# Attention whose first exponentials are turned by transposes, with two tiles of look-ahead

**Profile.** One profiled execution on the slowest core, in us unless ns is written; L12 is line 12 of the kernel. 1 busy time (PEld: TensorE's weight loads), 2 busy tenths in 40 slices (PEclk: granted clock), 3 DMA queues, 4 the chain that ended last, 5 costly groups with the idle time before them and its releaser, 6 DMA issues. The chain is left out here.

```text
span 2228.5 us, 22766 instructions
## 1 busy us (share of the span) xinstructions
PE 1986.1 (89%) x8560; PEld 1085.5 (49%) x8560; DVE 813.3 (36%) x1573; ACT 400.1 (18%) x691; POOL 138.0 (6%) x139
## 2 busy tenths in 40 slices
PE   7999998798867999999999999999988888788782
PEld 4553335454434666666568776666463333233230
DVE  3426524422214455555645454232253111111015
ACT  2335531001003222222211102111110000000000
POOL 0001010222210000000000000000002111111000
PEclk9999998899987999999999999999979999899996
DMA  8402103799967111111012223222359999999982
GB/s 231 154 34 89 55 3 156 243 419 418 417 255 216 57 47 56 55 49 34 25 60 84 65 65 123 76 77 73 132 210 365 427 425 425 425 426 426 425 368 115
DMA packets 169279, 434.73 MB, mean 195 GB/s; under 512 B 25742, under 2 KB 129934, under 8 KB 143853
## 3 DMA queue, kind: packets, MB, share of 16 engines
q1 hardware_dynamic: 158212, 417.52, 49.3%
q0 software_dynamic: 10864, 16.08, 2.1%
q10 hardware_dynamic: 120, 0.03, 0.0%
HBM read 428.44 MB, written 24.74 MB: 203 GB/s over the span
## 5 line engine op out<-in xcount | busy, mean ns | idle before, releaser
L1464 PE MATMUL bank<-stream,work 128*64 128x256 f32 (+1 forms) x864 | 300.4, 505 | 44.5 <-DMA stream<-in_w 30.7
L1465 PE MATMUL bank<-stream,work 128*64 128x256 f32 (+1 forms) x864 | 300.5, 505 | 0.0
L1626 PE MATMUL bank<-hT,stream 128*128 128x512 f32 x512 | 232.5, 597 | 0.7 <-ACT hT L1006 0.7
L1568 DVE TENSOR_TENSOR work<-bank,work 64x512 f32<-64x512 f32 (+1 forms) x70 | 39.1, 559 | 420.7 <-ACT work L1523 404.8
L1464 PEld LDWEIGHTS bank<-stream,work 128*64 128x64 f32 x864 | 121.6, 143 | 132.8 <-issue 67.1
L1477 PE MATMUL bank<-stream,work 128*64 128x512 f32 x592 | 138.9, 616 | 27.4 <-DVE work L1571 27.4
L1465 PEld LDWEIGHTS bank<-stream,work 128*64 128x64 f32 x864 | 121.6, 142 | 83.6 <-issue 70.2
L1626 PEld LDWEIGHTS bank<-hT,stream 128*128 128x128 f32 x512 | 94.2, 192 | 100.5 <-issue 99.4
L1523 ACT ACTIVATE work<-bank 64x512 f32<-64x512 f32 (+1 forms) x70 | 34.1, 488 | 477.2 <-PE bank L1465 426.8
L1948 PE MATMUL bank<-stream 128*128 128x256 f32 x480 | 112.8, 383 | 3.3 <-ACT work L1975 3.3
L2232 PE MATMUL bank<-work,stream 128*128 128x512 f32 x256 | 112.5, 592 | 0.0
(11 more groups left out here) (407 smaller groups left out, 2815.9 us busy)
## 6 DMA issues: line engine op xcount, KB each, us to landing
stream<-in_w SPq DMA_DIRECT2D x72, 2048.0 KB, 26.2
work<-in_w SPq DMA_DIRECT2D x20, 2048.0 KB, 26.3
stream<-in_w_in SPq DMA_DIRECT2D x68, 512.0 KB, 4.2
stream<-in_w_gate SPq DMA_DIRECT2D x26, 1024.0 KB
stream<-in_w_up SPq DMA_DIRECT2D x26, 1024.0 KB
stream<-in_w_down SPq DMA_DIRECT2D x20, 1024.0 KB
hT<-in_w SPq DMA_DIRECT2D x10, 2048.0 KB
stream<-in_w_in SPq DMA_DIRECT2D x16, 1024.0 KB, 5.4
```

The source lines that it names most:

```text
L1464: pe.matmul(bank[2 + s][other:other + 64, 0:m.ff], tokens, m.wg[slot][:, k, :], start=k == 0, stop=k == KD - 1)
L1465: last = pe.matmul(bank[2 + s][mine:mine + 64, 0:m.ff], tokens, m.wu[slot][:, k, :], start=k == 0, stop=k == KD - 1)
L1568: dve.tensor_tensor(m.h[mine, :], bank[2 + s][mine, 0:m.ff], m.sg[mine, :], ALU.mult).then_inc(m.h_ready, 1)
L1626: last = pe.matmul(bank[4 + c % 2][:, :], w_hg[:, c, k, :], hT[:, k, :], start=k == 0, stop=k == KD - 1)
```

**Timings so far.**

| | before |
|---|---|
| time, median of 3 (lowest to highest) | 2229.51 us (2226.34 to 2231.87) |
| span of the profiled execution | 2228.5 us |
| TensorE matmul busy, whole span | 1986.1 us (89%) |
| VectorE busy | 813.3 us (36%) |
| ScalarE busy | 400.1 us (18%) |
| TensorE busy in 40 to 360 us | all 20-us stretches between 17.9 and 20.0 us |
| TensorE granted clock in 40 to 360 us | 1.00 |
| VectorE: scores + bias and maximum, 128x512 | 687 ns mean |
| ScalarE: copy of a 128x512 bank | 597 ns mean |

**Computes.**

```python
# branch A, for each dilation, then merged by softmax of lse
scores = einsum('bhrnqd,bhrnkd->bhrnqk', qblk, kb) * (dh ** -0.5)
scores = where(valid, scores + bias, NEG_INF)
m = max(scores, axis=-1, keepdims=True)
p = exp(scores - m)
l = sum(p, axis=-1, keepdims=True)
o = einsum('bhrnqk,bhrnkd->bhrnqd', p, vb) / l
lse = (m + log(l))[..., 0]
# branch B
sc = (einsum('bqhd,bkhd->bhqk', qn, k_nope) + einsum('bqhd,bkhd->bhqk', qr, k_r)) * scale
p = softmax(sc, axis=-1)
out = einsum('bhqk,bkhd->bqhd', p, v)
```

**Patch.** The tiles of `sc`, which hold the exponentials of the first scores, are now kept (three buffers a head in place of two) and each is turned by four 128x128 transposes a head into banks 2 and 3. ScalarE copies bank 2 into `PT`, VectorE bank 3. `turned_scores`, the second exponential, the reversed table, `rows` and `place_rows` (with the rows of ones and their memsets on GpSimd and VectorE) are gone. A turned tile has 128 queries and all 512 keys, so `values` now closes the sum over four key chunks for 128 queries in one call, by eight matmuls of 128 columns where it had two of 512. The first scores run two tiles ahead, over the pair's border. The sums are turned after the fourth tile, not after the third, and `spread_sums` stands further back. The bias table has two buffers, in a part of `stream` that `w_o` also uses, so `w_o` is loaded after the last table was used.

```diff
...
-        toep = stream[:, 6400:6400 + 2 * TOEP].rearrange("p (j n) -> p j n", j=2)
+        toep = [stream[:, a:a + 2 * TOEP].rearrange("p (j n) -> p j n", j=2) for a in (6400, 14336)]
...
-        toep_rev, at = cut(at, 2, TOEP)
...
-        sc, at = cut(at, 2, 2, SEQ)
+        sc, at = cut(at, 2, 3, SEQ)
...
-        def lse_row(p, j):
-
-            return (64 if j == 0 else 0) if is_a(p) else NOPE + ROPE
-
-        def st_rows(p, j):
-
-            return slice(0, P) if is_a(p) and j else slice(0, lse_row(p, j) + NT)
+        def ahead_of(p, i):
+
+            return (p, i + 2) if i < 2 else (p + 1, i - 2)
...
                         pe.wait_ge(q_roped, 2 * (p - PAIRS) + 2)
-                    if p:
-                        pe.wait_ge(row_ready, 2 * p)
                     if BUFFER[p] and not is_a(p):
-                        pe.wait_ge(shared, 2 * (p - PAIRS))
+                        pe.wait_ge(shared, p - PAIRS)
                 for j in range(2):
...
                               stop=True).then_inc(s_done, 1)
-
-            def rows(p):
-
-                pe.wait_ge(biased, 8 * p + 8)
-                for j in range(2):
-                    last = pe.transpose(bank[j][0:NT, 0:P], nmax[:, NT * j:NT * j + NT], ident[:, :])
-                last.then_inc(turned_rows, 1)
...
-            def turned_scores(p, i):
+            def turned_rows_of(p, i):
...
                 for j in range(2):
-                    if i == 0:
-                        pe.wait_ge(row_ready, 2 * p + j + 1)
+                    pe.wait_ge(exp_done, 2 * n + j + 1)
                     if n:
-                        pe.wait_ge(pt_ready, 2 * n - 1 + j)
-                    r = st_rows(p, j)
-                    pe.matmul(bank[2 + j][:, :], kbuf[BUFFER[p]][r, j, i * P:(i + 1) * P], qbuf[BUFFER[p]][r, j, :], start=True,
-                              stop=True).then_inc(st_done, 1)
+                        pe.wait_ge(pt_ready[j], n)
+                    for k in range(NT):
+                        last = pe.transpose(bank[2 + j][:, k * P:(k + 1) * P], sc[:, j, n % 3, k * P:(k + 1) * P], ident[:, :])
+                    last.then_inc(st_done, 1)
...
                         pe.wait_ge(vb_ready, NT)
-                pe.wait_ge(pt_ready, 2 * n + 2)
                 for j in range(2):
-                    col = (p % PAIRS) * P + j * A_DIM
-                    last = pe.matmul(bank[4][64 * j:64 * j + 64, :], (vA if is_a(p) else vB)[:, i, col:col + A_DIM],
-                                     PT[:, j, i % 2, :], start=i == 0, stop=i == NT - 1)
+                    pe.wait_ge(pt_ready[j], n + 1)
+                for k in range(NT):
+                    for j in range(2):
+                        col = (p % PAIRS) * P + j * A_DIM
+                        last = pe.matmul(bank[4][64 * j:64 * j + 64, i * P:(i + 1) * P],
+                                         (vA if is_a(p) else vB)[:, k, col:col + A_DIM],
+                                         PT[:, j, i % 2, k * P:(k + 1) * P], start=k == 0, stop=k == NT - 1)
                 last.then_inc(av_done, 1)
...
-            pe.wait_ge(table_ready, 4)
-            for i in range(NT):
+            pe.wait_ge(table_ready, 2)
+            for i in range(2):
...
-                project(1, min(i, 2), max(i - 2, 0), 1 if i < 2 else 2)
-            rows(0)
+                project(1, i)
...
-                    turned_scores(p, i)
+                    turned_rows_of(p, i)
...
-                    scores(p + 1, i)
+                    scores(*ahead_of(p, i))
+                    if p == 0 and i < 2:
+                        project(1, 2, i, 2)
...
                         sum_squares(0)
-                    if i == 2:
-                        sums(p)
-                spread_sums(p)
+                sums(p)
                 if p == 0:
                     project(2, 0)
+                    spread_sums(p)
                     values(p, NT - 1)
-                    rows(p + 1)
                     project(2, 1)
...
                     latents(1)
+                    spread_sums(p)
                     values(p, NT - 1)
-                    rows(p + 1)
                     latents(2)
...
                 elif p < LAST - 2:
-                    values(p, NT - 1)
                     for j in range(2):
                         up_queries(p + 3, j)
-                    rows(p + 1)
+                    values(p, NT - 1)
+                    spread_sums(p)
                 elif p == LAST - 2:
-                    values(p, NT - 1)
                     pe.wait_ge(w_o_in, 16)
...
                     out_project(0, 0, 0)
-                    rows(p + 1)
+                    values(p, NT - 1)
+                    spread_sums(p)
                 else:
+                    out_project(0, 1, 0)
                     values(p, NT - 1)
-                    out_project(0, 1, 0)
-                    rows(p + 1)
+                    spread_sums(p)
             for i in range(NT):
-                turned_scores(LAST, i)
+                turned_rows_of(LAST, i)
                 if i:
                     values(LAST, i - 1)
-                if i == 0:
-                    pe.wait_ge(row_ready, 2 * LAST + 2)
-                if i == 2:
-                    sums(LAST)
-                out_project(1, i // 2, 0, 2 * (i % 2), 2 * (i % 2) + 2)
+                if i < 2:
+                    scores(LAST, i + 2)
+                else:
+                    if i == 2:
+                        pe.wait_ge(biased, 8 * (LAST + 1))
+                    else:
+                        sums(LAST)
+                    out_project(1, i - 2, 0)
+            values(LAST, NT - 1)
             spread_sums(LAST)
-            values(LAST, NT - 1)
-            pe.wait_ge(pt_ready, 8 * (LAST + 1))
             for h in range(2):
+                pe.wait_ge(pt_ready[h], NT * (LAST + 1))
                 out_project(2, h, 0)
...
                 if is_a(p) and i == 0:
-                    dve.wait_ge(toep_in, 16 + 32 * p + 32)
+                    dve.wait_ge(toep_in[p % 2], 32 * (p // 2) + 32)
                 for j in range(2):
                     dve.wait_ge(s_done, 2 * n + j + 1)
-                    if n >= 2:
-                        dve.wait_ge(exp_done, 2 * (n - 2) + j + 1)
+                    if n >= 3:
+                        dve.wait_ge(st_done, 2 * (n - 3) + j + 1)
                     m = NT * j + i
                     dve.memset(held[:, m:m + 1], 0.0)
-                    dve.tensor_tensor_reduce(sc[:, j, i % 2, :], bank[j][:, :], toep_tile(toep, j, i) if is_a(p) else zeros, -1.0,
+                    dve.tensor_tensor_reduce(sc[:, j, n % 3, :], bank[j][:, :], toep_tile(toep[p % 2], j, i) if is_a(p) else zeros, -1.0,
                                              HUGE, ALU.add, ALU.min, nmax[:, m:m + 1]).then_inc(biased, 1)
-            def biased_turned(p, i):
+            def copy_turned(p, i):
                 n = p * NT + i
-                if i == 0:
-                    dve.wait_ge(toep_rev_in, 16 + 32 * p + 32)
-                for j in range(2):
-                    dve.wait_ge(st_done, 2 * n + j + 1)
-                    if n >= 2:
-                        dve.wait_ge(av_done, n - 1)
-                    dve.tensor_tensor(PT[:, j, i % 2, :], bank[2 + j][:, :], toep_tile(toep_rev, j, i), ALU.add).then_inc(added, 1)
+                dve.wait_ge(st_done, 2 * n + 2)
+                if n >= 2:
+                    dve.wait_ge(av_done, n - 1)
+                dve.tensor_copy(PT[:, 1, i % 2, :], bank[3][:, :]).then_inc(pt_ready[1], 1)
...
             def place_sums(p):
-                dve.wait_ge(turned_rows, 3 * p + 2)
+                dve.wait_ge(turned_rows, 2 * p + 1)
                 for j in range(2):
...
-                dve.wait_ge(turned_rows, 3 * p + 3)
+                dve.wait_ge(turned_rows, 2 * p + 2)
...
-
-            def place_rows(p):
-
-                dve.wait_ge(turned_rows, 3 * p + 1)
-                for j in range(2):
-                    r = lse_row(p, j)
-                    dve.tensor_tensor(qbuf[BUFFER[p]][r:r + NT, j, :].rearrange("p (a b) -> p a b", a=NT),
-                                      bank[j][0:NT, 0:P].unsqueeze(1).to_broadcast([NT, NT, P]),
-                                      ident[0:NT, 0:NT].unsqueeze(2).to_broadcast([NT, NT, P]), ALU.mult).then_inc(row_ready, 1)
...
-            for i in range(NT):
+            for i in range(2):
...
-                if i == 2:
-                    keys(1)
-            place_rows(0)
+            keys(1)
...
-                    if is_a(p):
-                        biased_turned(p, i)
-                    biased_scores(p + 1, i)
-                    if i == 0:
-                        invert(p)
+                    copy_turned(p, i)
+                    biased_scores(*ahead_of(p, i))
...
-                        place_sums(p)
+                        invert(p)
+                place_sums(p)
...
-                    place_rows(p + 1)
...
```

(120 more changed lines are left out.)

**Outcome.** Change in run time: -1.5%.

| | before | changed |
|---|---|---|
| time, median of 4 | 2229.24 us (2226.34 to 2231.87) | 2198.44 us (2194.68 to 2200.96) |
| ratio, 95% interval | | 0.9854 [0.984, 0.9868], 1.5% faster |
| span of the profiled execution | 2228.5 us | 2199.0 us |
| TensorE matmul instructions | 8560 | 9056 |
| last sum of squares at the attention's end, start | 331.1 us | 299.1 us |

The forecast was 2206 us, within 2195 to 2223: the direction and the range held, but the gain was 30.8 us (29 to 36 us by the interval of the ratio) where 23 was forecast. The attention ends 32.0 us earlier, which is all of the gain within that interval.

What follows compares the result with a forecast made beforehand. The prediction took TensorE's instruction list to bound the attention; -27 - 5.7 + 3 + 2.5 + 4 = -23 us gave 2206 us, within 2195 to 2223, with 0.85 for faster by over 0.3%.

Steps and rivals of the forecast that it cites:

- TensorE's list sets the attention's length: Attention: TensorE runs almost without a gap, so whatever leaves its list ends the attention earlier, and later stages shift with it.
- Transposes for second scores: Attention tiles on TensorE: eight 128x128 transposes replace the second scores, 0.85 us less for each of 32 tiles, 27 us.
- The row of maxima: Pair borders: dropping the transposed row saves 0.22 us a pair and 0.78 us of VectorE waiting in five, 5.7 us.
- Short value matmuls: Values: 16 instructions of 128 columns for 4 of 512; if heads still overlap, 1.0 to 1.2 us a tile, +3 us.
- the strongest way to the other side: Values: the two heads' matmuls don't overlap, 1.86 us a tile, 27 us more; with copy waits 2235 us; slower 0.05.
- ScalarE as a bound in branch A: A pairs: two exponentials of 0.72 + 0.19 us and a copy may bind; 0.15 us for 16 tiles, +2.5 us.
- New waits at the borders: Pair ends and the attention's start and end: new waits costing 4 us.

**Why the prediction was right in direction and low in size.**

**Main cause.** The kernel is faster because TensorE's list in the attention became shorter, and TensorE was the bound there before and after: it waited for 6.8 us of 306 before and 3.6 of 275 after. Eight transposes in place of the second scores shortened a tile from 3.98 to 3.11 us in branch A and from 4.64 to 3.81 us in branch B: 16 x 0.87 + 16 x 0.83 = 27.2 us. Leaving out the turned row of maxima (the row written beneath the queries, so that the second scores came out shifted) was worth 7.4 us more: so much earlier did the attention of the kernel before end with this row alone left out. Together that is 34.6 us; about 2 us come back as new waits (1.3 us for the normalising of branch A's outputs, 0.5 us for the placed sums, 0.3 us for one copy). That makes 32.5 us; the attention, measured to the start of its last matmul that sums squares, ended 32.0 us earlier, and the kernel took 30.8 us less. What this sum leaves out is each under 0.6 us and nearly cancels: the first scores start 0.36 us later, and the latents' wait is shorter by 0.5 us more than the row explains.

**That TensorE's list sets the attention's length: right, shown.** With every transpose issued twice a tile became 0.88 us longer on TensorE, 28.2 us in all, and the attention 27.2 us longer. What the attention gains reaches the end: the changed kernel, unaltered and timed a second time, had a ratio of 0.9842 [0.9823, 0.9862], which is 35 us (31 to 39), for an attention 31.5 us shorter.

**Transposes for second scores, 27 us forecast: right.** The trace gives 27.2 us. The price was in the trace of the kernel before: eight transposes of latents in 1.02 us, and the new ones took 0.97 to 1.03 us. The Trainium skill ("TensorE: Matmul & The Clock Gate", Part 4: PE-mode transpose) gives some 275 ns for a transpose in a kernel's context. The trace agrees as far as a single record goes: its mean length is 276 ns, as is that of an ordinary matmul of 128 columns, and the ends of both are modelled. It is not what one costs in a row: eight take 1.02 us, 128 ns each, and further ones 110 ns. The granted clock was 1.00 over the whole attention, before and after.

**The row of maxima, 5.7 us forecast: right in kind, too small.** With this row alone left out of the kernel before, the attention ended 7.4 us earlier. The step that was mis-sized is 0.22 us for the row's transposes and 0.78 us of waiting behind them: the place costs 1.16 us from the row's start to the next one, since its last transpose is not hidden either. In the five pairs that is 0.8 us more. And the forecast missed that VectorE's 1.4 us of writing the row also held up the latents behind it: TensorE waited 1.9 us for them with the row and 1.1 us without it.

**Short value matmuls, +3 us forecast: too cautious, mechanism shown.** The forecast feared that splitting the product with the values into 128-column pieces would lose some overlap of the two heads. Values took 1.02 to 1.03 us a tile with 16 instructions of 128 columns, against 1.01 with four of 512: under 0.7 us over all tiles. The two heads' column halves overlap fully because the matmuls alternate: one instruction of each head starts every 0.109 us, 0.006 us apart. With all four chunks of one head ahead of the other's, the second head's instructions started 0.49 us after the first's, a tile's values took 1.51 us and the attention 14.9 us more. This was the strongest way to the other side in the forecast (1.86 us a tile, 27 us); even without the alternation it cost little more than half of that, 15.7 us, since the heads still overlapped in part, and the kernel, at 2207.27 us, stayed faster than before. The Trainium skill (the same page, "Why this matters for your kernels", the row on small M) says that matmuls whose outputs lie in different column groups run concurrently; the trace agrees for the alternating order, with 16 instructions in 1.02 us where each head's eight alone take 0.109 us apiece, and shows that the order of issue decides how much of it is had.

**ScalarE as a bound in branch A, +2.5 us forecast: wrong.** The step was to add the mean of the exponential (0.72 us) and that of the accumulator's read (0.19 us), twice a tile, and to give back 0.15 us a tile because ScalarE might not keep up. In the timeline the next exponential starts 0.72 us after the first; the read overlaps it. So ScalarE's copy frees the bank 0.27 us before the next transposes need it, and costs nothing. It is a near thing: with both reads added, 0.38 us, the copy would by estimate have come 0.11 us too late.

**New waits at the borders, 4 us forecast: 2.1 us measured.** The waits, the values, ScalarE and the row explain the difference to the forecast: 3 + 2.5 + 4 us were reserved and about 2.8 needed (2.1 of waits, 0.7 of values), and the row gave 1.7 us more. All these errors lie on one side, and the 27 us of the main term were met to 0.2 us, so that the forecast came out low by 8 us and still within its range.

**What the forecast took for granted: two tiles of look-ahead.** The sum counted only matmuls and didn't price the look-ahead. With the same instructions but the first scores only one tile ahead, a tile's transposes stand right behind its scores and wait for bias, maximum and exponentials; an A tile takes 5.08 us in place of 3.11, the attention ends at 331.3 us, against 331.1 before the change, and the kernel took 2226.76 us in one execution. That the sum came near is in this point luck: the look-ahead was in the change and did its work, but the forecast had given no reason why it would suffice. So the order is as much of the cause as the list: the shorter list gives the 32 us, and without the second tile of look-ahead all 32 us are waited away.

Not shown: that a later end of the attention is in part taken up behind it. The kernel with the values head by head had an attention 14.9 us longer than the changed one, and a ratio to the kernel before that is only 8.0 us worse; but what follows the attention took 1899.9 us in one execution of the changed kernel and 1893.6 us in another, so the 6.9 us that are missing may be no more than this spread.

**What to carry to other kernels.**

Where an engine runs without gaps, price a change by that engine's steps from start to start in the timeline, and not by the printed lengths or means: by its mean record a transpose looked more than twice as dear as it was (276 for 110 to 128 ns), and an exponential with its read a quarter (0.91 for 0.72 us). A producer whose result goes through two other engines must be issued so far ahead that their latency is covered; check that before counting the matmuls saved. Two half-width outputs overlapped fully when their matmuls alternated, at 128 columns too (1.02 for 1.51 us).

**What the runs showed of the hardware.**

- Float32 transposes of 128x128 back to back: 0.97 to 1.03 us for eight, 1.90 us for sixteen, 110 ns for each further one, in spite of a mean length of 276 ns.
- Float32 matmuls with 64 output partitions and 128 columns, two column halves: 16 instructions in 1.02 us when the halves alternate, 1.51 us when one half comes first. Each half starts an instruction every 0.109 us; with one half first, the other starts 0.49 us later, when five of the first's eight have started.
- ScalarE's exponential with an accumulated sum, 128x512: two in a row start 0.72 us apart, with the accumulator's read (0.18 us) hidden beside the next.
